# Scores times values in a retention layer: three products of rounded halves in place of plain fp32

**Profiler page.** The page is one execution under the profiler, slowest core; times in us unless marked ns, Lnnn a source line. Parts: engine busy times, 40 slices in busy tenths (PEclk is TensorE's granted clock), DMA queues, the critical chain, the costliest instruction groups (busy, mean ns, idle before and its releaser), DMA issues.

```text
span 1273.0 us, 14955 instructions
## 1 busy us (share of the span) xinstructions
PE 1249.7 (98%) x5710; PEld 1018.4 (80%) x5710; DVE 682.9 (54%) x744; ACT 540.3 (42%) x672; POOL 59.3 (5%) x53
## 2 busy tenths in 40 slices
PE   7999999999999999999999999999999999999997
PEld 6878788788788788788888888888878687887875
DVE  5545365364373463464464576444446475665765
ACT  6344243342342343343334355233346374472553
POOL 1010100100100100100100111000000000000000
PEclk9999999999999999999999999999999899999999
DMA  9636645546456465564564485646434234444432
GB/s 334 238 132 199 198 165 176 187 165 206 157 187 207 142 208 179 165 209 154 165 231 143 161 272 198 201 132 231 166 107 158 99 133 165 163 134 137 160 104 96
DMA packets 129302, 221.61 MB, mean 174 GB/s; under 512 B 6768, under 2 KB 39744, under 8 KB 129008
## 3 DMA queue, kind: packets, MB, share of 16 engines
q1 hardware_dynamic: 127360, 213.94, 50.4%
q0 software_dynamic: 1712, 7.07, 1.8%
q10 hardware_dynamic: 192, 0.08, 0.0%
HBM read 218.96 MB, written 2.10 MB: 174 GB/s over the span
## 4 chain that ended last, share of the span: by engine, by line
PE 98%; DVE 1%; DMA 0%; ACT 0%; issue 0%; POOL 0%; POOLq 0%; DVEq 0%; ACTq 0%
PE acc L924 28%; PE acc L926 28%; PE acc L925 28%; PE side L961 2%; PE side L1058 2%; PE side L1143 2%; PE side L1084 1%; PE side L925 1%; PE side L926 1%; PE side L924 1%; PE side L1130 1%; PE side L1145 1%; PE side L953 1%; PE side L997 1%; PE side L1006 1%; PE side L1004 1%
## 5 line engine op out<-in xcount | busy, mean ns | idle before, releaser
L629 DVE TENSOR_TENSOR w_lo<-w_raw,w_hi 128x2048 fp32r<-128x2048 f32 x199 | 452.2, 2287 | 282.9 <-ACT w_hi L409 280.8
L924 PE MATMUL acc<-w_hi,hT_hi 128*128 128x512 f32 x1280 | 509.8, 398 | 3.4 <-DVE vw L662 1.5
L926 PE MATMUL acc<-w_hi,hT_lo 128*128 128x512 f32 x1280 | 499.9, 391 | 0.0
L925 PE MATMUL acc<-w_lo,hT_hi 128*128 128x512 f32 x1280 | 499.4, 390 | 0.0
L409 ACT CAST w_hi<-w_raw 128x2048 fp32r<-128x2048 f32 x199 | 374.3, 1908 | 130.2 <-PE acc L926 129.3
L924 PEld LDWEIGHTS acc<-w_hi,hT_hi 128*128 128x128 f32 x1280 | 241.2, 188 | 55.7 <-issue 5.4
L925 PEld LDWEIGHTS acc<-w_lo,hT_hi 128*128 128x128 f32 x1280 | 241.3, 189 | 50.6 <-issue 1.9
L926 PEld LDWEIGHTS acc<-w_hi,hT_lo 128*128 128x128 f32 x1280 | 240.9, 188 | 51.1
L924 PE MATMUL acc<-w_hi,yT_hi 128*128 128x512 f32 x264 | 104.3, 395 | 0.0
L926 PE MATMUL acc<-w_hi,yT_lo 128*128 128x512 f32 x264 | 102.9, 390 | 0.0
L925 PE MATMUL acc<-w_lo,yT_hi 128*128 128x512 f32 x264 | 102.8, 389 | 0.0
(11 more groups left out here) (145 smaller groups left out, 767.9 us busy)
## 6 DMA issues: line engine op xcount, KB each, us to landing
w_raw<-in_ret_w_in SPq DMA_DIRECT2D x192, 512.0 KB, 4.6
w_raw<-in_nsa_w_in SPq DMA_DIRECT2D x112, 512.0 KB, 4.6
w_raw<-in_ret_w_out SPq DMA_DIRECT2D x64, 512.0 KB, 4.8
w_raw<-in_nsa_w_out SPq DMA_DIRECT2D x32, 512.0 KB, 4.9
res<-in_x SPq DMA_DIRECT2D x4, 512.0 KB, 8.9
arena<-in_nsa_cmp_w_k POOLq DMA_DIRECT2D x1, 2048.0 KB, 12.8
arena<-in_nsa_cmp_w_v POOLq DMA_DIRECT2D x1, 2048.0 KB, 12.2
out<-w_raw SPq DMA_DIRECT2D x4, 512.0 KB, 3.3
```

The costliest lines, as they stand in the source:

```text
L629: dve.tensor_tensor(w_lo[:, s, :, :], w_raw[:, s, :, :], w_hi[:, s, :, :].bitcast(F32), ALU.subtract).then_inc(lo_done, 1)
L924: pe.matmul(o, xT_hi[:, k0 + i, tok], w_hi[:, s, i, :], start=a, stop=False)
L925: pe.matmul(o, xT_hi[:, k0 + i, tok], w_lo[:, s, i, :], start=False, stop=False)
L926: ins = pe.matmul(o, xT_lo[:, k0 + i, tok], w_hi[:, s, i, :], start=False, stop=z)
```

**Starting point.**

| | before |
|---|---|
| time, median of 3 runs | 1273.14 us (1271.37 to 1273.62) |
| profiled execution, span | 1273.0 us |
| TensorE busy with matmuls | 1249.7 us, 98% |
| VectorE busy | 682.9 us, 54% |
| ScalarE busy | 540.3 us, 42% |
| mean granted TensorE clock | 0.996 |

**Task.**

```python
proj = h @ w_in
q, k, v, gate = jnp.split(proj, [RET_QK_W, 2 * RET_QK_W, 2 * RET_QK_W + RET_V_W], axis=-1)
...
scores = jnp.einsum('bhnd,bhmd->bhnm', qc, kc) * decay_intra
o = (jnp.einsum('bhnm,bhmv->bhnv', scores, vc)
     + jnp.einsum('bhnd,bhdv->bhnv', qc, state) * q_decay)
...
o = (o - mu) * lax.rsqrt(var + EPS)
y = jax.nn.silu(gate.astype(jnp.float32)) * o
return y.astype(h.dtype) @ w_out
```

**Patch.** The masked scores and the values are each kept as a rounded half and a rest. ScalarE casts `sT` to `sT_hi` and writes the values straight from PSUM as `v_hi`; VectorE forms `sT_lo = sT - sT_hi` and `v_lo = acc * rstd - v_hi`, the latter from PSUM. TensorE does hi x hi, hi x lo and lo x hi for each of the three tiles, nine float32r matmuls in the place of three fp32 ones. The PSUM pair of the values is now released by VectorE behind `v_lo`. The gated result `y_sb` is written over `silu_gate`. The tiles of the retention are allocated under their own names, in memory that `arena` then shares.

```diff
@@ -122,6 +122,21 @@
         last_group_yT = hT_hi[:, 0:KPC, :], hT_lo[:, 0:KPC, :]
 
 
+        with ExitStack() as first_layer:
+            def early(name, shape, dt=F32):
+                return first_layer.enter_context(nc.sbuf_tensor(name, shape, dt))
+
+            decays = early("decays", [P, H, 2 * P])
+            v_hi = early("v_hi", [P, TT, COLS], F32R)
+            v_lo = early("v_lo", [P, TT, COLS], F32R)
+            silu_gate = early("silu_gate", [P, TT, COLS])
+            qT = early("qT", [P, 2, S])
+            kT = early("kT", [P, 2, S])
+            sT = early("sT", [P, 3 * P])
+            sT_hi = early("sT_hi", [P, 3 * P], F32R)
+            sT_lo = early("sT_lo", [P, 3 * P], F32R)
+        y_sb = silu_gate
+
         arena = sb("arena", [P, 7616])
 
         def piece(at, *dims):
@@ -135,14 +150,6 @@
                 v = v.rearrange("p (a b c) -> p a b c", a=dims[0], b=dims[1])
             return v
 
-
-        decays = piece(0, H, 2 * P)
-        v_sb = piece(2048, TT, COLS)
-        silu_gate = piece(3072, TT, COLS)
-        y_sb = piece(4096, TT, COLS)
-        qT = piece(5120, 2, S)
-        kT = piece(5632, 2, S)
-        sT = piece(6144, 3 * P)
 
         w1 = piece(0, CMP_LEN, DH)
         rawT = piece(4096, G, S)
@@ -189,7 +196,8 @@
         const_made, table_loaded = sem("const_made"), sem("table_loaded")
 
         qkT_psum, qT_ready, kT_ready = sem("qkT_psum"), sem("qT_ready"), sem("kT_ready")
-        sT_psum, sT_ready, o_psum = sem("sT_psum"), sem("sT_ready"), sem("o_psum")
+        sT_psum, sT_masked, sT_hi_done, sT_ready, o_psum = sem("sT_psum"), sem("sT_masked"), sem("sT_hi_done"), sem("sT_ready"), sem("o_psum")
+        v_hi_done = sem("v_hi_done")
         stats_done, mv_done, head_rstd_step, head_rstd_done = sem("stats_done"), sem("mv_done"), sem("head_rstd_step"), sem("head_rstd_done")
         side_read = sem("side_read")
         y_ready = sem("y_ready")
@@ -346,7 +354,7 @@
             pool.dma_start(stage[CMP_LEN:2 * CMP_LEN, 1, 0:P], cmp_pos_v[0]).then_inc(pos_in, 16)
             pool.memset(minus_half[:, :], -0.5).then_inc(const_made, 1)
             pool.wait_ge(x_in[CG - 1], 16)
-            pool.dma_start(decays, decay).then_inc(decays_in, 16)
+            pool.dma_start(decays[:, :, :], decay).then_inc(decays_in, 16)
             pool.dma_start(slopes[:, :], neg_slopes).then_inc(alibi_in, 16)
             pool.dma_start(dist[:, :], distance).then_inc(alibi_in, 16)
             pool.dma_start(seen[:, :], cmp_seen).then_inc(alibi_in, 16)
@@ -465,12 +473,14 @@
                         squares(0, 2 + c)
                     if c == 4:
                         act.wait_ge(qkT_psum, h + 1)
-                        act.copy(qT, side[0][:, :].rearrange("p (a b) -> p a b", a=2)).then_inc(qT_ready, 1)
+                        act.copy(qT[:, :, :], side[0][:, :].rearrange("p (a b) -> p a b", a=2)).then_inc(qT_ready, 1)
+                    if c == 6:
+                        act.wait_ge(sT_masked, h + 1)
+                        act.copy(sT_hi[:, :], sT[:, :]).then_inc(sT_hi_done, 1)
                     if c == 7:
                         act.wait_ge(chunk_done, n0 + 8)
                         for t in range(TT):
-                            ins = act.activation(v_sb[:, t, :], acc[1][t][:, :], ACT.Copy, scale=rstd[:, 0, t:t + 1])
-                        ins.then_inc(acc_free[1], 1)
+                            act.activation(v_hi[:, t, :], acc[1][t][:, :], ACT.Copy, scale=rstd[:, 0, t:t + 1]).then_inc(v_hi_done, 1)
                     if c == 11:
                         act.wait_ge(chunk_done, n0 + 12)
                         for t in range(TT):
@@ -717,14 +727,23 @@
                         take(4 * q + 4, 0, stage, 0)
                     if c == 4:
                         dve.wait_ge(qkT_psum, h + 1)
-                        dve.tensor_copy(kT, side[1][:, :].rearrange("p (a b) -> p a b", a=2)).then_inc(kT_ready, 1)
+                        dve.tensor_copy(kT[:, :, :], side[1][:, :].rearrange("p (a b) -> p a b", a=2)).then_inc(kT_ready, 1)
                     if c == 5:
                         dve.wait_ge(sT_psum, h + 1)
                         if first:
                             dve.wait_ge(decays_in, 16)
                         mask = decays[:, bass.ds(h, 1), :].rearrange("p a b -> p (a b)")
                         dve.tensor_tensor(sT[:, 0:2 * P], side[2][:, 0:2 * P], mask, ALU.mult)
-                        dve.tensor_tensor(sT[:, 2 * P:3 * P], side[2][:, 2 * P:3 * P], mask[:, 0:P], ALU.mult).then_inc(sT_ready, 1)
+                        dve.tensor_tensor(sT[:, 2 * P:3 * P], side[2][:, 2 * P:3 * P], mask[:, 0:P], ALU.mult).then_inc(sT_masked, 1)
+                    if c == 6:
+                        dve.wait_ge(sT_hi_done, h + 1)
+                        dve.tensor_tensor(sT_lo[:, :], sT[:, :], sT_hi[:, :].bitcast(F32), ALU.subtract).then_inc(sT_ready, 1)
+                    if c == 7:
+                        for t in range(TT):
+                            dve.wait_ge(v_hi_done, TT * h + t + 1)
+                            ins = dve.scalar_tensor_tensor(out=v_lo[:, t, :], in0=acc[1][t][:, :], scalar=rstd[:, 0, t:t + 1],
+                                                           in1=v_hi[:, t, :].bitcast(F32), op0=ALU.mult, op1=ALU.subtract)
+                        ins.then_inc(acc_free[1], 1)
                     if c == 8:
                         head_stats(h)
                     if c >= 12:
@@ -1001,9 +1020,13 @@
                     if c == 8:
                         pe.wait_ge(sT_ready, h + 1)
                         pe.wait_ge(acc_free[1], u1 + 1)
-                        pe.matmul(side[0][:, :], sT[:, 0:P], v_sb[:, 0, :], start=True, stop=True)
-                        pe.matmul(side[1][:, :], sT[:, P:2 * P], v_sb[:, 0, :], start=True, stop=False)
-                        pe.matmul(side[1][:, :], sT[:, 2 * P:3 * P], v_sb[:, 1, :], start=False, stop=True).then_inc(o_psum, 1)
+                        for t, tiles in enumerate((((0, 0),), ((P, 0), (2 * P, 1)))):
+                            for n, (at, keys) in enumerate(tiles):
+                                w = slice(at, at + P)
+                                pe.matmul(side[t][:, :], sT_hi[:, w], v_hi[:, keys, :], start=(n == 0), stop=False)
+                                pe.matmul(side[t][:, :], sT_hi[:, w], v_lo[:, keys, :], start=False, stop=False)
+                                ins = pe.matmul(side[t][:, :], sT_lo[:, w], v_hi[:, keys, :], start=False, stop=(n == t))
+                        ins.then_inc(o_psum, 1)
                 if not first:
                     for j in range(CG):
                         if j == 0:
```

**After the run.** The kernel needs nearly the same time, 0.31% less.

| | before | after |
|---|---|---|
| time, median of 7 runs | 1273.42 us (1271.37 to 1274.33) | 1269.46 us (1268.98 to 1270.40) |
| ratio to before | | 0.9969, 95% interval 0.9959 to 0.9979 |
| profiled execution, time | | 1269.46 us |
| profiled execution, span | 1273.0 us | 1267.7 us |
| TensorE busy with matmuls | 1249.7 us | 1244.6 us |

The change makes the kernel faster by 3.96 us, 0.31%.

What follows compares the result with a forecast made beforehand. TensorE was taken to bound the kernel, 98% of the chain being matmuls. Eight heads giving back 0.54 us each, 4.3 us, took 1273.1 to 1268.8 us; the prediction was 1268.9 us, range 1267.0 to 1271.2.

Steps and rivals of the forecast that it cites:

- That TensorE bounds the stretch: Retention product and whole kernel: matmuls are 98% of the chain of waits, so the sum is TensorE's own time.
- The saving of a head: Product in each head: 2.58 us fp32 against 2.04 us for nine float32r matmuls, 0.54 us back, 4.3 us over eight.
- Two instructions for one fp32 matmul: Plain fp32 product of one head: 2.58 us, 0.43 us for each of its six instructions.
- That the new work fits in gaps: ScalarE and VectorE have room; `v_lo` should end about 415.5 us, some 3 us before TensorE reaches the product.
- That writing the gated result over the gate is worth no time: Gated result written in place: only saves memory, no time put on it.
- The way to the other side: VectorE reaches `v_lo` only behind next `w_lo`: about 1.5 us wait a head, 12 us in all, 1281 us; held unlikely.

**Why the prediction was right.**

The cause of the 4.0 us (1273.42 to 1269.46) is TensorE's own time in one product of each of the eight retention heads: 2.57 us as plain fp32, 2.09 us as nine float32r matmuls. From one head's product to the next 92.81 us passed before the change and 92.31 us after it. With the product alone put back to fp32 and everything else of the change left in place, that distance was 92.81 us again, and the kernel took 1273.45 us beside 1274.04 us of the kernel before the change, run along with it, a ratio of 0.9998 (0.9986 to 1.0010).

- **That TensorE bounds the stretch.** Right. Its matmuls are 98% of the chain before and after. Nine matmuls added to the product cost 16.3 us over eight heads, 2.04 us a head, so nothing of it hides behind another engine.
- **The saving of a head, put at 0.54 us (2.58 less nine times 0.227), 4.3 us in all.** Right in kind, and the one term that was somewhat mis-sized: a head gives back 0.50 us, 4.0 us in all. The nine take 0.232 us each, 2.09 us, not 2.04, so the product itself gives back 0.48 us; the other 0.02 us or so lies in the stream right behind it, whose next eleven matmuls took 2.55 us behind the fp32 product and 2.52 us behind the nine. The price had been read from the steady stream; behind a switch from the stream into other work the first nine or so matmuls ran some 5 ns slower, as a second set of nine with the same operands, back at 0.227 us, shows. The mis-sized term is about half of the 0.6 us by which the forecast of 1268.9 us was low; the other half is the median of the kernel before, 1273.14 us over the three runs then known and 1273.42 us over seven.
- **Two instructions for one fp32 matmul, at 0.43 us each.** Right: an fp32 matmul of 512 columns costs 0.86 us, 3.8 times the 0.227 us of a float32r one. Three float32r matmuls for one fp32 matmul therefore save 0.48 of 2.57 us in the product, 19%. The Trainium skill, FP8 and Floating Point Precision, section TensorE Precision Notes, puts a true fp32 product at four passes through the array. The trace's ratio of 3.8 is near that; three passes of equal cost for four would save a quarter, an estimate from that page, and the measured 19% is less because a quarter of the fp32 matmul is 0.215 us and a float32r one took 0.227 to 0.232 us.
- **That the new work fits in gaps.** Right. `v_lo`, the rest of the values, was ready 3.3 us before TensorE came to it; about 3 us had been forecast. VectorE's 14.8 us and ScalarE's 3.5 us of added busy time cost nothing, as the kernel with only the product put back shows: both engines are as busy there (697.9 and 543.7 us), and a head takes its old time.
- **That writing the gated result over the gate is worth no time.** Right as far as the runs go: that same run has it too, together with the new placement, and they were not timed apart.
- **The way to the other side: `v_lo` behind the next `w_lo`, 1.5 us of wait in each head, 1281 us.** It did not come about, because the program puts `v_lo` first. With the two exchanged the kernel took 1282.4 us, 11.6 us of it in waits for `v_lo`. The price was right within 1.5 us; left out of it was that the first matmul behind each wait, with nothing ahead of it to overlap, adds 0.47 us in place of 0.23.

**What to carry to other kernels.**

In this kernel, where one engine is nearly all of the chain, the change was worth the difference in that engine's own time, 0.50 us a head times eight, whatever it added on engines with gaps, because their new work was ready in time. Whether it is in time is a matter of place in the in-order program: the same two operations one place later turned a gain of 4 us into a loss of 8 (1282.4 us, beside 1274.0 us of the kernel before on the same chip). Take the price of a few matmuls slipped into a stream from other slipped-in ones, not from the stream: here 0.232 us, not 0.227. And where a change repeats in each head, compare the distance from one head to the next: 92.81 against 92.31 us shows in one profile of each kernel what single times of whole executions, which spread over some 4 us, do not.

**What the runs showed of the hardware.**

Behind a gap in its work TensorE's clock can fall to half, 1.2 of 2.4 GHz, and how many matmuls then run slowly differed between executions. In the second layer, whose code did not change, seven stream matmuls of 0.43 us followed one gap in the profile of the kernel before (granted clock 0.51 over 3 us) and one in that of the changed kernel (0.95); with the nine matmuls issued twice it was three of 0.41 to 0.43 us, with the product put back to fp32 one of 0.41 us, with the late `v_lo` none. TensorE had idled about 1.5 us for a copy and then 1.2 us more shortly ahead of it. The Trainium skill, TensorE: Matmul & The Clock Gate, Part 1: The HAM clock gate, says that the count of slow matmuls varies from run to run of the same kernel at its start. These profiles show such a difference in the middle of a program. The 1.45 us waits of the run with the late `v_lo`, each between long stretches of matmuls, brought no such fall: the matmuls behind them took 0.23 us from the second on.

The executions of the kernel before differ too: in 13 of them on one chip, five with a mean granted clock of 0.998 spanned 1269.2 to 1270.0 us, and eight at 0.996 or 0.997 spanned 1271.9 to 1273.6 us. That is over half of this change's gain, so a gain of this size is not read from the time of one execution of each kernel, and that the two medians differ by just the 4.0 us of the eight heads is in part luck.
